# The start of a streaming encoder step on eight cores: values ahead of all queries, value weights in row halves, another order of transfers and evacuations

## Chip, cores and metric

The kernel runs on the 8 cores of one Trainium2 chip. Every core computes the same program on its own rows. The metric is device time in microseconds of the slowest core, as the median of three runs.

## What is computed

One inference step of a one-layer encoder, all in float32. The part that matters here is the start:

```
h = x * rsqrt(mean(x*x) + EPS) * g_mix
z = h @ w_in + b_in        # qa | ka va | qb kb vb | forget logits | gates
branch A: windowed attention of qa on ka, va (window of 128 frames)
branch B: attention of qb on kb, vb with decays from the forget logits
x = x + (sigmoid(ga) * (A @ w_oa) + sigmoid(gb) * (B @ w_ob)) @ w_out
x = x + SwiGLU(rmsnorm(x));  y = rmsnorm(x)
```

There are 1024 prompt rows and 64 sample rows of width 1024. Keys and values are needed for all 1088 rows in every core; queries and gates only for the core's own 136 rows (128 of the prompt, 8 of the sample).

## The kernel before

**Weights.** All weights come as chunks of 128 x 1024 floats (512 KB) through a ring of five buffers `w_raw`, in the order of the list `CHUNKS` (lines 61 to 68). SyncE issues them in that order (lines 446 to 460), and waits ahead of each until the chunk that held its buffer is free: a query or gate chunk when its TensorE block is done, a value or key chunk when it has been split (below), an x tile when its rows are split. The order is: queries 0 and 1, four value chunks (`vb`), seven x tiles, queries 2 to 7, gates 0 to 2, `ka`, `va`, four `kb`. The core's own rows `x_first` are issued by ScalarE (line 960), the sample rows `x_smp` by SyncE behind the second value chunk.

**Values and keys.** They are computed nearly exactly: each float operand is split into a rounded high part, which ScalarE makes (`split_hi` line 887 for weights, `high` line 932 for rows), and the rest, which VectorE makes (`split_lo` line 1173, `low` line 1191). `three` (line 540) is the three products of one k step. A `value_block(c, x)` (line 579) is 24 products for one column half c and one tile of rows x (x = 0 the core's own rows, 1 the sample rows, 2 to 8 the others). Half c uses the value chunks 2c and 2c+1, each of which holds 128 columns for all eight k steps. The forget weights (`wf_raw`, 8 more columns of half 0) are transferred by GpSimd once the first query chunk has landed (line 475).

**Norm.** h is scaled with g_mix first; the root of the mean square is applied afterwards. For each tile ScalarE squares (`square`, line 919), VectorE adds the eight parts up (`summed`, line 1177), TensorE sums over partitions (`statistics`, line 571, one column), ScalarE takes the root (`token_root`), VectorE inverts it. GpSimd multiplies each later x tile with g_mix (line 488), once ScalarE has squared it. In ScalarE's program `square(2)` stands behind `token_root(1)` (lines 980 and 981), so behind `statistics(1)` of TensorE.

**Queries and gates.** They are single float32 products, 8 to a block (`own_block`, line 544). Query blocks 0 and 1 run ahead of the values on rows that aren't normalised yet, and VectorE multiplies their results by the inverse root (`query`, line 1204). VectorE then normalises `h_own` (line 1259), and query blocks 2 to 7 and gates 0 to 2 follow the last value block, on banks 0 to 2 of PSUM in turn. ScalarE evacuates them (`queries`, line 896): query 7 stands behind the high split of `ka` there:

```
            for i in range(2, 7):
                queries(i)
            split_hi(CH["ka", 0])
            queries(7)
            split_hi(CH["va", 0])
            gate(GATES_TURNOVER[0])
```

Gate 2 uses the bank of query 7. Then TensorE turns the inverse roots (line 626), and the key blocks begin (`key_block`, line 560), with `ka` first. The attention, the merge and the feed-forward part follow; the change doesn't touch them.

Of the kernel before, what the change touches and what calls it, by code (L numbers as in the profile page):

```python
# [13 lines left out]
P = 128  # L14
# [45 lines left out]
Q_FIRST = 2  # L60
QUERY = [("qb", j) for j in range(4)] + [("qa", j) for j in range(4)]
CHUNKS = QUERY[:Q_FIRST] + [("vb", j) for j in range(4)] + [("x", t) for t in range(7)] + QUERY[Q_FIRST:]
# [39 lines left out]
for _j in range(Q_FIRST):  # L102
    DENSE.append((("q", _j), _j, "dve"))
# [4 lines left out]
for _j in range(Q_FIRST, 8):  # L108
    DENSE.append((("q", _j), _j % 3, "act"))
# [97 lines left out]
def build_program():  # L207
# [33 lines left out]
    with ExitStack() as ctx:  # L241
# [74 lines left out]
        q_tmp = place("q_tmp", [P, 4, OWN], at=V0)  # L316
# [70 lines left out]
        xg_ready, q_taken = new_sem("xg_ready"), new_sem("q_taken")  # L387
# [33 lines left out]
        def half_of(t, i):  # L421
            name = CHUNKS[i]
            if name[0] == "vb":
                at, n = V_COLS[name[1] // 2]
                return t[:, at:at + KD * n].rearrange("p (k n) -> p k n", k=KD)[:, :, P * (name[1] % 2):P * (name[1] % 2) + P]
            at = 1024 * (SPLIT_INDEX[i] % PARTS)
            return t[:, at:at + 1024].rearrange("p (k n) -> p k n", k=KD)

# [17 lines left out]
        @block.sync  # L446
        def _(sp):
            sp.dma_start(par[:, :], par_d).then_inc(par_landed, 16)
            for i in range(N_CHUNKS):
                if SLOT_HELD[i] is not None:  # L450
                    sp.wait_ge(*raw_free(SLOT_HELD[i]))
                elif i >= WIDE_FROM:

                    sp.wait_ge(pe_dense, EVENT[LAST_BEFORE])
                src = x_d[CHUNKS[i][1]] if CHUNKS[i][0] == "x" else wts_d[i]
                sp.dma_start(w_raw[:, RAW_SLOT[i], :], src).then_inc(landed[RAW_SLOT[i]], 16)
                if i == CH["vb", 1]:
# [12 lines left out]
            sp.wait_ge(y_stored, 16 * 2)  # L470
# [3 lines left out]
        def _(g):  # L474
            g.wait_ge(*landed_at(CH["qb", 0]))
            g.dma_start(wf_raw[:, :, :], wf_d.rearrange("p (k h) -> p k h", k=KD)).then_inc(wf_landed, 16)
            g.wait_ge(*landed_at(CH["vb", 1]))
# [5 lines left out]
            for t in range(7):  # L483
                tile = k8(w_raw, RAW_SLOT[CH["x", t]])
                g.wait_ge(squared, t + 3)
                if t == 0:
                    g.wait_ge(par_landed, 16)
                nc.gpsimd.tensor_tensor(tile, tile, par[:, PAR["g_mix"]:PAR["g_mix"] + KD].unsqueeze(2).broadcast_to([P, KD, P]), ALU.mult).then_inc(tile_scaled, 1)
# [40 lines left out]
        def _(pe):  # L529
# [61 lines left out]
            def query_block(i, ready=None):  # L591
                own_block(GROUP_AT["q", i], CH[QUERY[i]], h_own, ready=ready)
# [12 lines left out]
            value_block(0, 1)  # L605
            parts_ready(CH["vb", 3])
            value_block(1, 0)
# [7 lines left out]
            for i in range(Q_FIRST, 8):  # L615
                query_block(i)
# [269 lines left out]
        def _(a):  # L886
            def split_hi(i):
# [6 lines left out]
                nc.scalar.copy(half_of(w_hi, i), k8(w_raw, RAW_SLOT[i])).then_inc(hi_done, 1)  # L894

            def queries(i):
# [3 lines left out]
                if i < Q_FIRST:  # L900
                    a.wait_ge(emptied["dve"], EMPTIED[n][1])
                    src = q_tmp[:, p, :]
                else:
                    a.wait_ge(pe_dense, EVENT["q", i])
                    src = ps[:, DENSE[n][1], 0:OWN]
# [6 lines left out]
                last.then_inc(q_taken if i < Q_FIRST else emptied["act"], 1)  # L912
# [19 lines left out]
            def high(x):  # L932
                c0, w = TILE[ORDER[x]]
                if x == 0:
                    a.wait_ge(xg_ready, KD)
                    src = h_own[:, :, 0:P]
                elif x == 1:
                    a.wait_ge(smp_scaled, 1)
                    src = x_smp[:, :, :]
# [62 lines left out]
            gate(GATES_TURNOVER[1])  # L1002
            gate(GATES_TURNOVER[2])
# [157 lines left out]
        def _(v):  # L1161
# [11 lines left out]
            def split_lo(i):  # L1173
                v.wait_ge(hi_done, SPLIT_INDEX[i] + 1)
                nc.vector.tensor_tensor(half_of(w_lo, i), k8(w_raw, RAW_SLOT[i]), half_of(w_hi, i).bitcast(F32), ALU.subtract).then_inc(lo_done, 1)  # L1175
# [15 lines left out]
            def low(x):  # L1191

                c0, w = TILE[ORDER[x]]
                src = h_own[:, :, 0:P] if x == 0 else x_smp[:, :, :] if x == 1 else k8(w_raw, RAW_SLOT[CH["x", ORDER[x]]])
# [8 lines left out]

            def query(i):

                n = GROUP_AT["q", i]
                v.wait_ge(pe_dense, EVENT["q", i])
                if i >= 4:
                    v.wait_ge(q_taken, i - 3)
                nc.vector.tensor_tensor(q_tmp[:, i % 4, :], ps[:, DENSE[n][1], 0:OWN], inverse[:, :], ALU.mult).then_inc(emptied["dve"], 1)  # L1210
# [34 lines left out]
            split_lo(CH["vb", 0])  # L1245
# [3 lines left out]
            query(0)  # L1249
            split_lo(CH["vb", 1])  # L1250
            v.wait_ge(wf_hi_done, 1)
            nc.vector.tensor_tensor(v_part(w_lo, 0)[:, :, 2 * P:2 * P + HEADS], wf_raw[:, :, :], v_part(w_hi, 0)[:, :, 2 * P:2 * P + HEADS].bitcast(F32), ALU.subtract).then_inc(wf_ready, 1)  # L1252
            token_inverse(0)
            summed(1)
            nc.vector.tensor_tensor(x_smp[:, :, :], x_smp[:, :, :], par[:, PAR["g_mix"]:PAR["g_mix"] + KD].unsqueeze(2).broadcast_to([P, KD, DEC]), ALU.mult).then_inc(smp_scaled, 1)
            query(1)
            low(1)
            v.wait_ge(emptied["dve"], EMPTIED[GROUP_AT["q", 1]][1])
            nc.vector.tensor_tensor(h_own[:, :, :], h_own[:, :, :], inverse[:, :].unsqueeze(1).broadcast_to([P, KD, OWN]), ALU.mult).then_inc(own_scaled, 1)
            split_lo(CH["vb", 2])  # L1260
            split_lo(CH["vb", 3])
            token_inverse(1)
            v.wait_ge(q_taken, Q_FIRST)
# [15 lines left out]
            values_taken(1, 1)  # L1279
            for x in range(2, 9):  # L1280
# [291 lines left out]
def weight_stream(w_in, w_oa, w_ob, w_out, w_gu, w_down, cache_k, cache_v):  # L1572
# [16 lines left out]
    for j in range(4):  # L1589
        s[CH["vb", j]] = tiles(w_in, VB + P * j)  # L1590
# [114 lines left out]
```

## Time and profile before

| | us |
|---|---|
| runs | 390.91, 392.77, 389.94; median 390.91 |
| the profiled execution | 391.21 |
| spans of its cores 0 to 7 | 387.2, 387.2, 388.8, 389.6, 388.1, 386.3, 388.0, 384.1 |
| core 3, the slowest: TensorE busy | 365.8 (94%) |
| VectorE, ScalarE, GpSimd busy | 164.4, 104.6, 32.2 |

The profiled execution takes 1.6 us more than the span of its slowest core, from its first to its last instruction. All times below are counted from the first instruction of a core. A busy TensorE share of 94% leaves 24 us in which it did nothing; the table doesn't tell where.

### The profile page before, as it was taken

What the parts mean: (1) busy time and instruction counts of PE and PEld (TensorE: products, weight loads), DVE (VectorE), ACT (ScalarE), POOL (GpSimd) and SP (SyncE); (2) the same over time, 40 slices, a digit from 0 to 9 for tenths busy, and PEclk for the clock granted to TensorE, in tenths of its full rate; (3) what the DMA queues carried; (4) which work ended last, traced back from release to release, by engine and by line L of the source; (5) the groups of instructions that cost most, each with busy time, mean ns of one, the idle gap of its engine ahead of it and who ended that gap; (6) DMA issues with size and microseconds to landing.
All of it is one profiled execution on the core that took longest, in us unless ns stands there. A gap on an engine that the chain in (4) does not pass through costs nothing.

```text
span 389.6 us, 8230 instructions; the slowest of 8 cores (384.1 to 389.6 us)
## 1 busy us (share of the span) xinstructions
PE 365.8 (94%) x3085; PEld 349.3 (90%) x3085; DVE 164.4 (42%) x346; ACT 104.6 (27%) x223; POOL 32.2 (8%) x45
## 2 busy tenths in 40 slices
PE   1699999997999999999989999999999999999993
PEld 1599999997999999877768889999999999999992
DVE  6499989603317896425461214323222122111113
ACT  3464331136312336435444140113000000110000
POOL 0134250000100000710000000010000000000000
PEclk9989999998999999999999999999999999999997
DMA  7883237075500000799996399999999999998101
GB/s 206 294 216 115 80 101 230 6 243 183 218 0 2 0 3 1 196 342 284 317 343 220 111 262 328 329 344 341 290 325 293 283 291 277 285 286 282 59 2 58
DMA packets 22039, 78.33 MB, mean 201 GB/s; under 512 B 2856, under 2 KB 2984, under 8 KB 21864
## 3 DMA queue, kind: packets, MB, share of 16 engines
q1 hardware_dynamic: 20736, 73.91, 60.6%
q0 software_dynamic: 1120, 3.34, 3.0%
q8 instruction: 26, 0.43, 0.4%
q10 hardware_dynamic: 144, 0.56, 0.4%
q14 instruction: 13, 0.11, 0.1%
HBM read 76.18 MB, written 1.61 MB: 200 GB/s over the span
## 4 chain that ended last, share of the span: by engine, by line
PE 89%; DMA 4%; issue 2%; DVE 2%; ACT 1%; SPq 0%; DVEq 0%; ACTq 0%
PE ps L554 37%; PE ps L879 10%; PE ps L541 10%; PE ps L543 9%; PE ps L542 9%; DMA w_raw<-weights 4%; PE ps L700 2%; PE ps L669 2%; PE ps L728 2%; PE ps L776 1%; PE ps L835 1%; PE ps L722 1%; PE ps L626 1%; PE ps L816 0%; PE ps L657 0%
## 5 line engine op out<-in xcount | busy, mean ns | idle before, releaser
L554 PE MATMUL ps<-h,w_raw 128*128 128x136 f32 x704 | 81.9, 279 | 0.0
L554 PEld LDWEIGHTS ps<-h,w_raw 128*128 128x128 f32 x704 | 81.7, 190 | 0.0
L554 PE MATMUL ps<-h_own,w_raw 128*128 128x136 f32 x384 | 51.5, 294 | 11.0 <-DMA w_raw<-weights 8.2
L554 PEld LDWEIGHTS ps<-h_own,w_raw 128*128 128x128 f32 x384 | 49.2, 203 | 12.5 <-issue 12.3
L541 PE MATMUL ps<-w_hi,h_hi 128*128 128x264 f32 (+3 forms) x144 | 42.2, 293 | 3.4 <-DVE w_lo L1252 3.4
L543 PE MATMUL ps<-w_hi,h_lo 128*128 128x264 f32 (+3 forms) x144 | 41.4, 288 | 0.0
L542 PE MATMUL ps<-w_lo,h_hi 128*128 128x264 f32 (+3 forms) x144 | 41.3, 287 | 0.0
L879 PE MATMUL ps<-act,w_raw 128*128 128x136 f32 x352 | 40.9, 279 | 0.0
L879 PEld LDWEIGHTS ps<-act,w_raw 128*128 128x128 f32 x352 | 40.8, 190 | 0.0
L541 PE MATMUL ps<-h_hi,w_hi 128*128 128x384 f32 (+1 forms) x112 | 36.8, 328 | 0.0
L542 PE MATMUL ps<-h_lo,w_hi 128*128 128x384 f32 (+1 forms) x112 | 36.5, 326 | 0.0
L543 PE MATMUL ps<-h_hi,w_lo 128*128 128x384 f32 (+1 forms) x112 | 36.5, 326 | 0.0
L541 PEld LDWEIGHTS ps<-w_hi,h_hi 128*128 128x128 f32 (+1 forms) x144 | 26.9, 187 | 3.7 <-issue 3.7
L542 PEld LDWEIGHTS ps<-w_lo,h_hi 128*128 128x128 f32 (+1 forms) x144 | 27.0, 187 | 0.0
L543 PEld LDWEIGHTS ps<-w_hi,h_lo 128*128 128x128 f32 (+1 forms) x144 | 26.9, 187 | 0.0
L1152 ACT ACTIVATE silu_a<-silu_in 128x136 f32<-128x136 f32 x22 | 6.9, 316 | 65.3 <-DVE silu_in L1534 65.3
L1175 DVE TENSOR_TENSOR w_lo<-w_raw,w_hi 128x1024 fp32r<-128x1024 f32 x10 | 12.1, 1223 | 24.4 <-ACT w_hi L894 24.4
L541 PEld LDWEIGHTS ps<-h_hi,w_hi 128*128 128x128 f32 x112 | 21.0, 188 | 0.5 <-issue 0.3
L542 PEld LDWEIGHTS ps<-h_lo,w_hi 128*128 128x128 f32 x112 | 21.0, 188 | 0.0
L543 PEld LDWEIGHTS ps<-h_hi,w_lo 128*128 128x128 f32 x112 | 21.0, 188 | 0.0
L1534 DVE TENSOR_TENSOR up<-ps,rms 128x136 f32<-128x136 f32 x22 | 6.6, 299 | 32.5 <-PE ps L554 32.4
L1541 DVE TENSOR_TENSOR x<-ps,x 128x136 f32<-128x136 f32 x8 | 2.4, 300 | 35.1 <-PE ps L879 35.1
(249 smaller groups left out, 460.5 us busy)
## 6 DMA issues: line engine op xcount, KB each, us to landing
w_raw<-weights SPq DMA_DIRECT2D x132, 512.0 KB, 6.5
w_raw<-x_tiles SPq DMA_DIRECT2D x7, 512.0 KB, 4.5
window_bias_sb<-window_bias POOLq DMA_DIRECT2D x1, 1024.0 KB, 5.3
x_first<-x_own ACTq DMA_DIRECT2D x1, 544.0 KB, 4.8
x_own_sb<-x_own POOLq DMA_DIRECT2D x1, 544.0 KB, 11.6
y<-y_sb SPq DMA_DIRECT2D x2, 272.0 KB, 2.2
bv_rows<-b_values POOLq DMA_DIRECT2D x1, 260.0 KB, 6.5
x_smp<-x_sample_rows SPq DMA_DIRECT2D x1, 256.0 KB, 12.0
```

The source lines that it names most:

```text
L541: nc.tensor.matmul(out, l_hi, r_hi, start=start, stop=False)
L542: nc.tensor.matmul(out, l_hi, r_lo, start=False, stop=False)
L543: return nc.tensor.matmul(out, l_lo, r_hi, start=False, stop=stop)
L554: last = nc.tensor.matmul(ps[:, DENSE[n][1], 0:OWN] if out is None else out, w[:, k, :], x[:, y, 0:OWN], start=y == 0, stop=y == len(kts) - 1)
L626: last = nc.tensor.matmul(ps[:, DENSE[n][1], P * (t % 4):P * (t % 4) + w], inv_tok[0:w, t:t + 1].broadcast_to([w, P]), ident[0:w, 0:w], st ...
L669: nc.tensor.matmul(ps[:, 2 * e + c, :], qb[rows, p, :], k_t[rows, p, cols], start=True, stop=False)
L700: last = nc.tensor.transpose(ps[:, 4 + half, P * x:P * x + P], src, ident)
L728: last = nc.tensor.matmul(ps[rows, PV_BANK[v], 0:P], v_tok[:, kt, dims], src[:, 256 * kt + P * e:256 * kt + P * e + P], start=kt == 0, sto ...
L879: last = nc.tensor.matmul(ps[:, DENSE[n][1], 0:OWN], k8(w_raw, RAW_SLOT[i])[:, t % 8, :], act[:, k, :], start=k == 0, stop=k == NFF - 1)
L1152: nc.scalar.activation(silu_a[:, j % 2, :], silu_in[:, j % 2, :], ACT.Silu).then_inc(silu_ready, 1)
L1175: nc.vector.tensor_tensor(half_of(w_lo, i), k8(w_raw, RAW_SLOT[i]), half_of(w_hi, i).bitcast(F32), ALU.subtract).then_inc(lo_done, 1)
L1534: nc.vector.tensor_tensor(dst[:, j % 2, :], ps[:, DENSE[n][1], 0:OWN], rms[:, 1, :], ALU.mult).then_inc(emptied["dve"], 1)
```

## The change

- No query block runs ahead of the values. The value chunks lead `CHUNKS`, the x tiles follow, and all eight queries come behind them. All eight query blocks stand behind the last value block, on the normalised `h_own`, and are evacuated by ScalarE straight from PSUM; `query`, `q_tmp` and `q_taken` are gone.
- A value chunk now holds 256 columns for four k steps (a row half) instead of 128 columns for eight. `value_block(c, 0)` waits for its chunk ahead of k steps 0 and 4, instead of for both ahead of the first.
- SyncE issues `x_first` ahead of all chunks; the small table `par` goes to ScalarE's queue. The forget weights are issued by GpSimd at once.
- `high(0)` is made straight from `x_first` with g_mix as the scale, in eight instructions, ahead of `square(0)`. GpSimd scales the sample rows, into a tile of its own.
- The order of ScalarE and VectorE at the start follows the values; `h_own` is normalised behind the first four value evacuations.
- ScalarE evacuates all queries and gate 0 ahead of the split of `ka`.
- `statistics(0)` and `statistics(1)` each stand one value block later, and `square(2)` still stands behind `token_root(1)`.

```
-CHUNKS = QUERY[:Q_FIRST] + [("vb", j) for j in range(4)] + [("x", t) for t in range(7)] + QUERY[Q_FIRST:]
+CHUNKS = [("vb", j) for j in range(4)] + [("x", t) for t in range(7)] + QUERY
...
-for _j in range(Q_FIRST, 8):
+for _j in range(8):
     DENSE.append((("q", _j), _j % 3, "act"))
...
         def _(sp):
-            sp.dma_start(par[:, :], par_d).then_inc(par_landed, 16)
+            sp.dma_start(x_first[:, :, :], xown_d.rearrange("p (k n) -> p k n", k=KD)).then_inc(own_landed, 16)
...
         def _(g):
-            g.wait_ge(*landed_at(CH["qb", 0]))
             g.dma_start(wf_raw[:, :, :], ...).then_inc(wf_landed, 16)
-            g.wait_ge(*landed_at(CH["vb", 1]))
+            g.wait_ge(par_landed, 16)
+            g.wait_ge(smp_landed, 16)
+            nc.gpsimd.tensor_tensor(smp_scaled_x[:, :, :], x_smp[:, :, :], par[...], ALU.mult).then_inc(smp_scaled, 1)
...
                 for k in range(KD):
+                    if x == 0 and k % 4 == 0:
+                        parts_ready(CH["vb", 2 * c + k // 4])
...
-            query_block(0, xg_ready)
+            pe.wait_ge(wf_ready, 1)
+            value_block(0, 0)
             pe.wait_ge(sums_ready, 1)
             nc.tensor.matmul(ps[:, 3, 0:OWN], ones[:, :], own_sum[:, :], start=True, stop=True).then_inc(own_spread, 1)
-            query_block(1)
+            value_block(0, 1)
             pe.wait_ge(root_ready, 1)
             statistics(0)
-
-            parts_ready(CH["vb", 1])
-            pe.wait_ge(wf_ready, 1)
-            value_block(0, 0)
+            value_block(1, 0)
             statistics(1)
-            value_block(0, 1)
-            parts_ready(CH["vb", 3])
-            value_block(1, 0)
             value_block(1, 1)
...
-            a.dma_start(x_first[:, :, :], xown_d.rearrange("p (k n) -> p k n", k=KD)).then_inc(own_landed, 16)
+            a.dma_start(par[:, :], par_d).then_inc(par_landed, 16)
             a.wait_ge(one_filled, 1)
             nc.scalar.activation(root_tok[:, 15:16], one[:, :], ACT.Square)
+            high(0)
+            a.wait_ge(wf_landed, 16)
+            nc.scalar.copy(v_part(w_hi, 0)[:, :, 2 * P:2 * P + HEADS], wf_raw[:, :, :]).then_inc(wf_hi_done, 1)
+            split_hi(CH["vb", 0])
+            split_hi(CH["vb", 1])
             square(0)
-            high(0)
-            split_hi(CH["vb", 0])
+            high(1)
+            square(1)
+            split_hi(CH["vb", 2])
             a.wait_ge(own_spread, 1)
...
+            split_hi(CH["vb", 3])
             token_root(0)
-            a.wait_ge(bias_scaled, 1)
-            queries(0)
-            square(1)
-            high(1)
-            queries(1)
-            split_hi(CH["vb", 2])
-            split_hi(CH["vb", 3])
             token_root(1)
             square(2)
...
-            for i in range(2, 7):
+            a.wait_ge(bias_scaled, 1)
+            for i in range(8):
                 queries(i)
+            gate(GATES_TURNOVER[0])
             split_hi(CH["ka", 0])
-            queries(7)
+            gate(GATES_TURNOVER[1])
             split_hi(CH["va", 0])
-            gate(GATES_TURNOVER[0])
+            gate(GATES_TURNOVER[2])
             split_hi(CH["kb", 0])
...
                 nc.vector.tensor_scalar(h_own[:, k, :], x_first[:, k, :], ...).then_inc(xg_ready, 1)
+            v.wait_ge(xg_ready, KD)
+            low(0)
+            v.wait_ge(wf_hi_done, 1)
+            nc.vector.tensor_tensor(v_part(w_lo, 0)[:, :, 2 * P:2 * P + HEADS], wf_raw[:, :, :], ...).then_inc(wf_ready, 1)
+            split_lo(CH["vb", 0])
+            split_lo(CH["vb", 1])
             summed(0)
-            low(0)
+            low(1)
+            summed(1)
+            split_lo(CH["vb", 2])
+            split_lo(CH["vb", 3])
...
             values_taken(1, 1)
+            nc.vector.tensor_tensor(h_own[:, :, :], h_own[:, :, :], inverse[:, :]..., ALU.mult).then_inc(own_scaled, 1)
             for x in range(2, 9):
```

## Rows read from the trace of the kernel before

Columns of the stage view: stretch in us, its length, then for each engine the busy us and the count of instructions (TensorE, its weight loads, VectorE, ScalarE, GpSimd), the granted clock of TensorE, the DMA share and GB/s. Columns in order of time: start, us, engine, line, what.

**Rows 1.** Core 3 by stages: busy time and count by engine, granted clock

```profile
18.90:32.60 13.70, 13.61 (x98) 13.14 (x98) 12.41 (x18) 8.48 (x13) 4.84 (x3) 0.88 0.69 180
32.60:74.70 42.10, 42.07 (x352) 42.10 (x353) 37.48 (x57) 10.85 (x19) 10.15 (x7) 1.00 0.39 117
74.70:97.90 23.20, 20.51 (x164) 20.15 (x162) 4.30 (x5) 10.45 (x27) 0.00 (x0) 0.93 0.56 182
97.90:389.60 291.70, 282.56 (x2440) 267.09 (x2439) 98.98 (x241) 67.24 (x154) 14.73 (x28) 0.99 0.67 213
```

**Rows 2.** What TensorE waited for in core 3, whole span

```profile
PE ps L541 <- DVE w_lo L1252: 3.4, 1, 3.4
PE ps L554 <- ACT qa_s L911: 2.7, 1, 2.7
```

**Rows 3.** Landing of the second weight transfer: core 3, then core 2

```profile
L456 SPq DMA_DIRECT2D w_raw<-weights x1: 422/422/422, 2.0 to 2.0; - x1
...
DMA to landing us min/median/max: 7.6/7.6/7.6
...
DMA to landing us min/median/max: 9.6/9.6/9.6
```

**Rows 4.** Order of time, core 3, start: TensorE, ScalarE and VectorE

```profile
8.21 3.96 PE L554 MATMUL ps<-h_own,w_raw 128*128 128x136 f32 x16 [8.21 <-DMA w_raw<-weights]
11.96 0.66 PE L596 MATMUL ps<-own_sum,ones 128*128 128x136 f32 x2
...
13.66 1.04 ACT L894 CAST w_hi<-w_raw 128x1024 fp32r<-128x1024 f32 x1 [4.90 <-DMA w_raw<-weights]
...
7.55 0.72 DVE L1182 TENSOR_TENSOR sq<-sq 128x544 f32<-128x544 f32 x1
...
8.92 0.30 DVE L1189 TENSOR_TENSOR own_sum<-sq 128x136 f32<-128x136 f32 x1
...
14.81 1.23 DVE L1175 TENSOR_TENSOR w_lo<-w_raw,w_hi 128x1024 fp32r<-128x1024 f32 x1 [4.38 <-ACT w_hi L894]
```

**Rows 5.** Matmuls of line 554, core 3: before 12.2 us and 76 to 84

```profile
L554 PE MATMUL ps<-h_own,w_raw x16: 434/434/565, 8.2 to 11.7; 128*128 128x136 f32 x16
...
L554 PE MATMUL ps<-h_own,w_raw x72: 279/279/279, 75.7 to 83.9; 128*128 128x136 f32 x72
```

**Rows 6.** Order of time, core 3: from x tile 0 to its value block

```profile
24.52 2.00 ACT L930 ACTIVATE sq<-w_raw 128x1024 f32<-128x1024 f32 x2
...
25.78 4.25 POOL L488 TENSOR_TENSOR w_raw<-w_raw,par 128x1024 f32<-128x1024 f32 x2 [8.79 <-ACT sq L930]
...
25.96 2.31 DVE L1182 TENSOR_TENSOR sq<-sq 128x512 f32<-128x512 f32 x1
...
30.63 1.22 DVE L1196 TENSOR_TENSOR h_lo<-w_raw,h_hi 128x1024 fp32r<-128x1024 f32 x1
...
35.30 1.22 DVE L1196 TENSOR_TENSOR h_lo<-w_raw,h_hi 128x1024 fp32r<-128x1024 f32 x1
...
32.63 0.36 PE L541 MATMUL ps<-w_hi,h_hi 128*128 128x264 f32 x1
```

**Rows 7.** VectorE's first addition while GpSimd is idle, core 3

```profile
60.79 0.69 DVE L1182 TENSOR_TENSOR sq<-sq 128x512 f32<-128x512 f32 x1
```

**Rows 8.** Order of time, core 2: first value block of x tile 0

```profile
32.56 0.36 PE L541 MATMUL ps<-w_hi,h_hi 128*128 128x264 f32 x1 [0.74 <-DVE v_tok L1222]
```

**Rows 9.** The chain that ended last, core 3, 80 to 98 us

```profile
84.07 5.98 DMA w_raw<-weights
...
91.20 0.37 ACT qa L906
...
95.77 2.15 PE ps L626 x18
```

**Rows 10.** Granted clock in short stretches, core 3

```profile
91.80:95.20 3.40, 2.96 (x13) 2.99 (x14) 2.37 (x3) 2.92 (x5) 0.00 (x0) 0.50 0.63 227
```

**Rows 11.** Core 2 by stages

```profile
74.60:97.30 22.70, 20.68 (x163) 20.34 (x161) 4.74 (x7) 10.81 (x28) 0.00 (x0) 0.92 0.71 212
```

More of the change, by code:

```diff
@@ L101 @@
 DENSE = []
-for _j in range(Q_FIRST):
-    DENSE.append((("q", _j), _j, "dve"))
 V_BLOCKS = [(0, 0), (0, 1), (1, 0), (1, 1)] + [(_c, _n) for _n in range(2, 9) for _c in range(2)]
@@ L315, in build_program @@
         assert KV0 + 4 * KD * (3 * OWN + DEC) + 4 * OWN + 4 * 3 * P <= V0
-        q_tmp = place("q_tmp", [P, 4, OWN], at=V0)
+        smp_scaled_x = place("smp_scaled_x", [P, KD, DEC], at=V0)
         wf_raw = place("wf_raw", [P, KD, HEADS], at=V0 + 4 * 4 * OWN)
@@ L386, in build_program @@
         window_landed, clf_landed = new_sem("window_landed"), new_sem("clf_landed")
-        xg_ready, q_taken = new_sem("xg_ready"), new_sem("q_taken")
+        xg_ready = new_sem("xg_ready")
         wf_hi_done, wf_ready = new_sem("wf_hi_done"), new_sem("wf_ready")
@@ L424, in half_of, with raw_part @@
                 at, n = V_COLS[name[1] // 2]
-                return t[:, at:at + KD * n].rearrange("p (k n) -> p k n", k=KD)[:, :, P * (name[1] % 2):P * (name[1] % 2) + P]
+                return t[:, at:at + KD * n].rearrange("p (k n) -> p k n", k=KD)[:, 4 * (name[1] % 2):4 * (name[1] % 2) + 4, 0:2 * P]
             at = 1024 * (SPLIT_INDEX[i] % PARTS)
             return t[:, at:at + 1024].rearrange("p (k n) -> p k n", k=KD)
+        def raw_part(i):
+            if CHUNKS[i][0] == "vb":
+                return w_raw[:, RAW_SLOT[i], :].rearrange("p (k n) -> p k n", k=4)
+            return k8(w_raw, RAW_SLOT[i])
         def v_part(t, c):
@@ L474, in _ @@
         def _(g):
-            g.wait_ge(*landed_at(CH["qb", 0]))
             g.dma_start(wf_raw[:, :, :], wf_d.rearrange("p (k h) -> p k h", k=KD)).then_inc(wf_landed, 16)
-            g.wait_ge(*landed_at(CH["vb", 1]))
+            g.wait_ge(par_landed, 16)
+            g.wait_ge(smp_landed, 16)
+            nc.gpsimd.tensor_tensor(smp_scaled_x[:, :, :], x_smp[:, :, :], par[:, PAR["g_mix"]:PAR["g_mix"] + KD].unsqueeze(2).broadcast_to([P, KD, DEC]), ALU.mult).then_inc(smp_scaled, 1)
             g.dma_start(bv_rows[:, :], bv_d.broadcast_to([P, 512 + HEADS])).then_inc(bv_landed, 16)
@@ L614, in _ @@
             pe.wait_ge(own_scaled, 1)
-            for i in range(Q_FIRST, 8):
-                query_block(i)
+            for i in range(8):
+                own_block(GROUP_AT["q", i], CH[QUERY[i]], h_own)
             for j in GATES_TURNOVER:
@@ L893, in split_hi @@
                 a.wait_ge(*landed_at(i))
-                nc.scalar.copy(half_of(w_hi, i), k8(w_raw, RAW_SLOT[i])).then_inc(hi_done, 1)
+                nc.scalar.copy(half_of(w_hi, i), raw_part(i)).then_inc(hi_done, 1)
             def queries(i):
@@ L899, in queries @@
                 n = GROUP_AT["q", i]
[L900 to L905, printed above, removed]
+                a.wait_ge(pe_dense, EVENT["q", i])
+                src = ps[:, DENSE[n][1], 0:OWN]
                 nc.scalar.activation((qb, qa)[i // 4][:, p, :], src[:, 0:OWN_P], ACT.Identity, bias=b_q[:, i:i + 1], scale=SCALE)
@@ L911, in queries @@
                     last = nc.scalar.activation(out, src[rows, OWN_P:OWN], ACT.Identity, bias=b_q[rows, i:i + 1], scale=SCALE)
-                last.then_inc(q_taken if i < Q_FIRST else emptied["act"], 1)
+                last.then_inc(emptied["act"], 1)
             def gate(j):
@@ L934, in high @@
                 if x == 0:
-                    a.wait_ge(xg_ready, KD)
-                    src = h_own[:, :, 0:P]
-                elif x == 1:
+                    a.wait_ge(par_landed, 16)
+                    a.wait_ge(own_landed, 16)
+                    for k in range(KD):
+                        last = nc.scalar.activation(h_hi[:, k, c0:c0 + w], x_first[:, k, 0:P], ACT.Copy, scale=par[:, PAR["g_mix"] + k:PAR["g_mix"] + k + 1])
+                    last.then_inc(h_hi_done, 1)
+                    return
+                if x == 1:
                     a.wait_ge(smp_scaled, 1)
-                    src = x_smp[:, :, :]
+                    src = smp_scaled_x[:, :, :]
                 else:
@@ L993, in _ @@
                 token_root(x)
-            for i in range(2, 7):
+            a.wait_ge(bias_scaled, 1)
+            for i in range(8):
                 queries(i)
+            gate(GATES_TURNOVER[0])
             split_hi(CH["ka", 0])
-            queries(7)
+            gate(GATES_TURNOVER[1])
             split_hi(CH["va", 0])
-            gate(GATES_TURNOVER[0])
+            gate(GATES_TURNOVER[2])
             split_hi(CH["kb", 0])
-            gate(GATES_TURNOVER[1])
-            gate(GATES_TURNOVER[2])
             a.wait_ge(exp_in, 1)
@@ L1174, in split_lo @@
                 v.wait_ge(hi_done, SPLIT_INDEX[i] + 1)
-                nc.vector.tensor_tensor(half_of(w_lo, i), k8(w_raw, RAW_SLOT[i]), half_of(w_hi, i).bitcast(F32), ALU.subtract).then_inc(lo_done, 1)
+                nc.vector.tensor_tensor(half_of(w_lo, i), raw_part(i), half_of(w_hi, i).bitcast(F32), ALU.subtract).then_inc(lo_done, 1)
             def summed(x):
@@ L1193, in low @@
                 c0, w = TILE[ORDER[x]]
-                src = h_own[:, :, 0:P] if x == 0 else x_smp[:, :, :] if x == 1 else k8(w_raw, RAW_SLOT[CH["x", ORDER[x]]])
+                src = h_own[:, :, 0:P] if x == 0 else smp_scaled_x[:, :, :] if x == 1 else k8(w_raw, RAW_SLOT[CH["x", ORDER[x]]])
                 v.wait_ge(h_hi_done, x + 1)
@@ L1202, in token_inverse @@
                 nc.vector.reciprocal(inv_tok[0:w, t:t + 1], root_tok[0:w, t:t + 1]).then_inc(inv_ready, 1)
[L1204 to L1210, printed above, removed]
             def values_taken(c, x):
@@ L1241, in _ @@
                 nc.vector.tensor_scalar(h_own[:, k, :], x_first[:, k, :], par[:, PAR["g_mix"] + k:PAR["g_mix"] + k + 1], None, ALU.mult).then_inc(xg_ready, 1)
-            summed(0)
-            low(0)
+            v.wait_ge(xg_ready, KD)
+            low(0)
+            v.wait_ge(wf_hi_done, 1)
+            nc.vector.tensor_tensor(v_part(w_lo, 0)[:, :, 2 * P:2 * P + HEADS], wf_raw[:, :, :], v_part(w_hi, 0)[:, :, 2 * P:2 * P + HEADS].bitcast(F32), ALU.subtract).then_inc(wf_ready, 1)
+            split_lo(CH["vb", 0])
+            split_lo(CH["vb", 1])
+            summed(0)
+            low(1)
+            summed(1)
+            split_lo(CH["vb", 2])
+            split_lo(CH["vb", 3])
+            token_inverse(0)
             nc.vector.tensor_scalar(b_q[:, :], par[:, PAR["b_q"]:PAR["b_q"] + 8], SCALE, None, ALU.mult).then_inc(bias_scaled, 1)
-            split_lo(CH["vb", 0])
             v.wait_ge(root_ready, 1)
@@ L1248, in _ @@
             v.wait_ge(inverted, 1)
[L1249 to L1261, printed above, removed]
             token_inverse(1)
-            v.wait_ge(q_taken, Q_FIRST)
             v.wait_ge(bv_landed, 16)
@@ L1279, in _ @@
             values_taken(1, 1)
+            nc.vector.tensor_tensor(h_own[:, :, :], h_own[:, :, :], inverse[:, :].unsqueeze(1).broadcast_to([P, KD, OWN]), ALU.mult).then_inc(own_scaled, 1)
             for x in range(2, 9):
@@ L1589, in weight_stream @@
     for j in range(4):
-        s[CH["vb", j]] = tiles(w_in, VB + P * j)
+        columns = w_in[512 * (j % 2):512 * (j % 2) + 512, VB + 256 * (j // 2):VB + 256 * (j // 2) + 256]
+        s[CH["vb", j]] = columns.reshape(4, P, 256).transpose(1, 0, 2).reshape(P, 8, P)
     for j in range(NFF):
```

9 lines of the change are left out of this document (removed).

## The prediction

> **What bounds the kernel now.** I read the stages of the slowest core first, then TensorE's waits, then the order of time around each wait. In core 3 TensorE is busy for 42.07 of the 42.10 us of the value stage for the x tiles, and for 282.56 of the 291.70 us behind the start of the key blocks [rows 1]. So after 97.9 us nothing changes but the start time. What can move lies ahead: the wait of 8.2 us for the first weights [rows 4], 3.4 us ahead of the first value block and 2.7 us ahead of gate 2 [rows 2]. Of these, 3.4 and 2.7 end on VectorE's low parts and on the evacuation of query 7. The first eight matmuls of line 554 (16 records) take 3.96 us [rows 4], the later ones half of that: 434 ns against 279 for one record [rows 5], and a whole block of 16 records at the full rate is 1.86 us (8.2 us from the first to the last of 72 [rows 5]).
>
> The queries ahead of the values stand in time in which no value weight has landed. Taking them away frees nothing by itself; it moves 2 x 1.86 = 3.7 us of TensorE behind the values. So I follow two points: the start of the first value block of x tile 0 (32.63 us in core 3, 32.56 in core 2 [rows 6, 8]), behind which the value stage runs at TensorE's rate, and the start of the key blocks (97.9 and 97.3 [rows 1, 11]).
>
> **Part 1: up to x tile 0.** The two halves of the value weights for column half 0 now land where query chunks 0 and 1 landed, since as many bytes stand ahead of them. Call the landing of the second V1: 2.0 + 7.6 = 9.6 us in core 3, 2.0 + 9.6 = 11.6 in core 2 [rows 3]. From there:
>
> - `high(0)` is eight instructions now, between 1.04 for the same columns in one [rows 4] and 8 x 0.37 = 3.0 [rows 9]. The own rows stand ahead of the first chunk, which lands at 8.2 [rows 4], so I cost it at nothing; if they land with that chunk, the weights' parts start 3.0 late and V1 + 2.4 becomes V1 + 5.0. GpSimd's other transfers (`b_values`, the masks, the cached decays) now queue behind its wait for the sample rows, but are first wanted behind the rows of tile 0: nothing.
> - High part 1.04, low part 1.23 [rows 4], with the hand-overs 2.4 us: V1 + 2.4.
> - GpSimd now scales the sample rows, 512 columns. A tile of 1024 takes it 4.25 / 2 = 2.1 us [rows 6], so about 1.05. While it works, VectorE's additions stop: the first one took 2.31 us beside it and 0.69 without [rows 6, 7]. The sample rows land just behind V1, so one of VectorE's steps (the low part, or the sum behind it) waits. I take 1.05; bounds 0 and 2.1. The Trainium skill, "SBUF — State Buffer", Who interferes with whom, says that an instruction of VectorE with two SBUF inputs and one of GpSimd that reads SBUF exclude each other, and whichever starts first keeps the other out to its end. By that rule it is the full 1.05 whichever comes first; were there no such rule the sum would be 1.05 us lower.
> - `summed(0)` 1.67 us (7.55 to 9.22 [rows 4]): V1 + 5.1.
> - TensorE meanwhile does value block (0, 0): at the full rate 3.0 us (42.1 / 14 blocks [rows 1]). It starts cold as the first query block did [rows 5], in two halves, and ends about V1 + 5.8; the sum over partitions, 0.66 [rows 4], brings V1 + 6.5. The granted clock in that stretch is recorded as full, and by this record it would be V1 + 5.8. The Trainium skill, "TensorE: Matmul & The Clock Gate", What's actually happening, says that the throttled state is the default and that activity releases it; by that rule the first block is cold here too, and the doubled matmul times in the trace agree.
> - Blocks (0, 1) and (1, 0) with the statistics: 6.0, V1 + 12.5. `statistics(1)` used to stand behind one value block and now stands behind three; `token_root(1)` and so `square(2)` wait for it: V1 + 12.8. This is what eats the early start.
> - From `square(2)` to the block of tile 0: 24.52 to 32.63 [rows 6], 8.1 us: squares, GpSimd on two tiles in a row (4.25), VectorE stopped beside it, the low part (ends 31.85), and the evacuation of bank 4. V1 + 20.9.
>
> The result is 30.5 us in core 3 (2.1 earlier) and 32.5 in core 2 (0.1 earlier). Core 3 started its values late since its third chunk was late; the third chunk no longer matters in the new order.
>
> TensorE ends block (1, 1) at V1 + 15.5 and then idles for about 5 us where it idled for at most 0.8 (core 2, [rows 8]). Behind both longer pauses of core 3 the granted clock fell to 0.5, and one such stretch is 3.4 us long [rows 10] (the average of 0.88 over 18.9 to 32.6 us [rows 1] holds the other); it costs half its length, 1.7 us, if TensorE has work throughout, and nothing if it falls into the pause. I take half of it, 0.85.
>
> **Part 2: the values of the x tiles.** 42.1 us of TensorE either way [rows 1]. VectorE is busy for 37.5 of them, and gets 1.28 us more (the scaling of `h_own`, 1088 columns, by the 1.22 of 1024 columns [rows 6]). Its low parts are ready 0.8 us ahead of the block of tile 0 and 2.1 us ahead of tile 1's (36.5 against 32.63 + 6.0 [rows 6]), and the scaling comes behind that one. Cost 0, cover 2 us or more.
>
> **Part 3: queries, gates, turning.** Now 8 + 3 blocks: 11 x 1.86 = 20.4, plus the inverse roots 2.15 [rows 9]: 22.6 us. Before it was 9 x 1.86 = 16.7, the 2.7 of waiting, the half clock behind it and 2.15: 23.2 in core 3, 22.7 in core 2 [rows 1, 11]. Gate 2 no longer waits: query 7 is evacuated as soon as it is done. What is late next is `ka`. Its transfer is issued when query 6 is done, 7 x 1.86 = 13.0 us into the stage; it takes 6.0 [rows 9], and 2.4 for both parts: 21.4, or 1.2 ahead of its use. So the two added blocks fill time in which TensorE waited for `ka`'s bytes through ScalarE. Gain 0.5 us in core 3, 0.1 in core 2. Gates 1 and 2, evacuated behind the splits of `ka` and `va`, leave banks that are wanted later; the transfers of queries 5 to 7 run at one per block as before.
>
> **The sum.** Core 3: -2.1 + 0.85 + 0 - 0.6 = -1.9, so 387.7. Core 2 (span 388.8 before): -0.1 + 0.85 - 0.1 = +0.65, so 389.5. The slowest core moves from 389.6 to 389.5: -0.1. The profiled execution took 391.21 and the median is 390.91, 0.3 below it; from the median, 390.8. A measurement of this kernel tells about 1%, 3.9 us, from no change.
>
> **The rivals.**
>
> 1. *The early part pays* (0.20). GpSimd's scaling hits nothing (-1.05), the pause swallows the slow clock (-0.85), and leading with the own rows brings V1 forward by about 1 us, since `x_first` shared the bandwidth with the first chunk. All three: -3, 387.9. For it: rows 3 differ by 2 us between cores, so landings are loose. Against: the bytes ahead of V1 are the same.
> 2. *The two query blocks aren't covered* (0.13), the case on the other side. If `ka` takes more than 22.6 - 13.0 - 2.4 = 7.2 us from issue, TensorE waits for it behind all gates. Against it stands 6.0 [rows 9]; for it, transfers are issued back to back for longer, and the earliest ones needed 7.6 and 9.6 [rows 3]. At 9.6 it is +2.4, with the full slow clock (+0.85 more) +3.2: 394.0.
> 3. *VectorE becomes the bound of the value stage* (0.07). It is busy for 89% of it [rows 1]; if the scaling falls beside GpSimd's work it costs 1.28 + 2, and beyond the slack of 2 us the tiles are late: +1.3 to +2, 392.5.
>
> That the change doesn't reach the values at all, so that core 3 too starts tile 0 no earlier, is 0.85 - 0.6 = +0.3, 391.2, and lies inside the forecast.
>
> **Chances.** The forecast has 0.60, the rivals 0.20, 0.13 and 0.07. The forecast's own range is 388.9 to 392.7 (the scaling 0 to 2.1, the clock 0 to 1.7). Leaving out the outer ends of rivals 1 and 2 gives 387.8 to 393.6. Faster by over 1% (below 387.0) needs rival 1 and more: 0.09. Slower by over 1% (above 394.8) needs rival 2 with a late landing: 0.09. Within 1%: 0.82.
>
> **What would show it.** Right: no wait ahead of gate 2; a pause of 4 to 5 us of TensorE ahead of the first value block of tile 0, ended by VectorE's low part; the first value block of the kernel at 9.5 to 12 us in two halves with doubled matmul times; 22.6 us from the last value to `ka`; the first block of tile 0 within 1 us of 32 in the slowest core. Wrong: that block earlier than 30 in most cores (then `square(2)` didn't hang on `statistics(1)`, or V1 came earlier), a wait for low parts of `ka` behind the gates, or pauses at every x tile.

## The result, and the profile after

The changed kernel takes 393.04 us (median of 20 runs) against 390.94 before (20 runs); the ratio is 1.0049, with a 95% interval of 1.0035 to 1.0063. It is slower by 2.1 us, where 0.1 us faster was forecast. Both lie within the 1% called "no change", but the runs are many enough to tell them apart. Three of the changed kernel's runs (411.8 to 449.1 us) fell into a slower state that executions of most kernels here fall into now and then; all ratios, and the medians of the experiments below, are of the other runs alone, by which this kernel takes 392.96.

The stages of the slowest core, now core 0 (columns as in [rows 1]): from its first value block to that of x tile 0, the value stage, the queries with the gates, and the rest.

```profile
13.10:33.20 20.10, 15.07 (x102) 14.44 (x102) 14.43 (x22) 10.56 (x14) 7.59 (x7) 0.97 0.51 162
33.20:77.90 44.70, 44.63 (x351) 44.66 (x352) 36.97 (x58) 10.98 (x19) 10.05 (x7) 0.94 0.31 110
77.90:100.40 22.50, 22.50 (x195) 22.32 (x193) 1.94 (x4) 9.16 (x29) 0.00 (x0) 1.00 0.73 227
100.40:391.40 291.00, 282.35 (x2440) 267.18 (x2439) 101.33 (x243) 70.12 (x158) 14.73 (x28) 0.99 0.66 214
```

Against [rows 1], the value stage is 2.6 us longer although TensorE does the same 336 value products and never stops in it; its clock is the difference (0.94 against 1.00). The stage of the queries has eleven blocks instead of nine and yet takes 0.7 us less (22.50 against 23.20), since TensorE is busy for all of it. What TensorE waited for in core 0 (the answer to [rows 2]):

```profile
PE ps L542 <- DVE w_lo L1166: 13.2, 1, 13.2
PE ps L542 <- DVE v_tok L1205: 5.0, 1, 5.0
```

The first is the wait for the first value weights. The waits of 3.4 and 2.7 us are gone, and one of 5.0 has come, ahead of the block of x tile 0. The clock around it, core 0:

```profile
28.20:32.20 4.00, 0.05 (x1) 0.00 (x0) 3.90 (x3) 1.80 (x2) 3.00 (x2) 1.00 0.00 0
32.20:39.00 6.80, 5.74 (x27) 5.76 (x27) 6.59 (x12) 1.23 (x2) 1.90 (x1) 0.50 0.32 103
39.00:41.00 2.00, 2.00 (x18) 2.00 (x19) 1.44 (x4) 1.61 (x3) 0.14 (x1) 1.00 0.45 178
```

TensorE pauses from 28.3 to 33.3 and then works for 5.7 us at half clock: its products start 0.22 us apart there instead of 0.12. Half of 5.7 would be 2.9 us; the stage is 2.6 longer. ScalarE's `square(2)` stands behind `token_root(1)`, which had waited 2.90 us for the second statistics; the chain that ended last then shows what the pause waits for (the first row is ScalarE's own, the others are the chain):

```profile
25.41 0.26 ACT L943 ACTIVATE root_tok<-ps,eps 64x1 f32<-64x1 f32 x1 [2.90 <-PE ps L578]
...
25.57 1.05 ACT sq L920
26.72 0.70 DVE sq L1173
27.51 1.94 DVE sq L1175
29.55 0.80 DVE tile_sum L1180
30.88 0.39 issue
31.27 1.21 DVE h_lo L1187
32.62 0.40 DVE v_tok L1205
```

The addition of 1.94 us (0.43 without GpSimd beside it) and the one behind it stand there for GpSimd's two tiles, as in [rows 6].

To compare without the luck of one core, this table has the mean over all eight cores of each profiled execution, worked out from the start of the same matmuls in the traces. "Start" is the first value product, "tile 0" the first of x tile 0, "values" the end of the value stage, "ka" the first key product.

| us, mean of 8 cores | start | start to tile 0 | tile 0 to values | values to ka | ka to end | end |
|---|---|---|---|---|---|---|
| before | 17.5 | 14.0 | 42.1 | 22.3 | 291.6 | 387.4 |
| after | 11.8 | 19.7 | 44.5 | 22.5 | 291.1 | 389.5 |
| filled pause | 11.7 | 19.4 | 42.1 | 22.7 | 291.1 | 386.9 |
| early squares | 11.8 | 17.8 | 43.8 | 22.5 | 291.2 | 387.1 |
| old evacuation | 12.0 | 19.5 | 44.5 | 26.3 | 291.2 | 393.5 |
| before, new evacuation | 17.4 | 14.2 | 42.1 | 18.8 | 291.4 | 383.9 |
| early low part | 11.9 | 15.3 | 42.1 | 22.5 | 291.4 | 383.2 |
| params lead | 12.0 | 19.8 | 44.5 | 22.5 | 291.1 | 389.8 |
| column chunks | 13.8 | 19.8 | 44.6 | 22.5 | 291.3 | 392.1 |
| after, warm start | 12.1 | 19.0 | 44.5 | 22.5 | 291.0 | 389.1 |
| early low part, warm start | 12.1 | 14.9 | 42.1 | 22.5 | 291.2 | 382.7 |

The change starts the values 5.7 us earlier and gives all of it back before tile 0 (17.5 + 14.0 = 31.5, 11.8 + 19.7 = 31.5); then 2.4 us go to the slow clock.

### The profile page after: what moved, and what is told of

Same layout as the page of the kernel before. It is cut to its first block, busy times and chain, and to the rows that moved or that the text cites. A ratio compares the mean times of both kernels' runs of the same rounds, so it can differ in the third digit from the quotient of the medians.

```text
span 391.4 us, 8225 instructions; the slowest of 8 cores (387.3 to 391.4 us)
## 1 busy us (share of the span) xinstructions
PE 364.6 (93%) x3085; PEld 348.6 (89%) x3085; DVE 162.1 (41%) x343; ACT 106.0 (27%) x230; POOL 33.3 (9%) x46
## 4 chain that ended last, share of the span: by engine, by line
PE 91%; DVE 3%; DMA 2%; ACT 2%; issue 2%; DVEq 0%; ACTq 0%
PE ps L555 39%; PE ps L873 10%; PE ps L542 10%; PE ps L544 9%; PE ps L543 9%; PE ps L694 2%; PE ps L663 2%; PE ps L722 2%; DMA par<-params 2%; PE ps L770 1%; PE ps L829 1%; ACT h_hi L928 1%; PE ps L716 1%; PE ps L621 1%; DVE sq L1175 0%
## 5 line engine op out<-in xcount | busy, mean ns | idle before, releaser
L542 PE MATMUL ps<-w_hi,h_hi 128*128 128x264 f32 (+3 forms) x144 | 44.1, 306 | 18.2 <-DVE w_lo L1166 13.2
L555 PE MATMUL ps<-h_own,w_raw 128*128 128x136 f32 x384 | 47.1, 281 | 0.1
L555 PEld LDWEIGHTS ps<-h_own,w_raw 128*128 128x128 f32 x384 | 45.3, 190 | 1.4 <-issue 1.2
L542 PEld LDWEIGHTS ps<-w_hi,h_hi 128*128 128x128 f32 (+1 forms) x144 | 28.5, 198 | 18.7 <-issue 18.7
L544 PE MATMUL ps<-w_hi,h_lo 128*128 128x264 f32 (+3 forms) x144 | 42.8, 297 | 0.0
L543 PE MATMUL ps<-w_lo,h_hi 128*128 128x264 f32 (+3 forms) x144 | 42.7, 297 | 0.0
L543 PEld LDWEIGHTS ps<-w_lo,h_hi 128*128 128x128 f32 (+1 forms) x144 | 28.5, 198 | 0.0
L544 PEld LDWEIGHTS ps<-w_hi,h_lo 128*128 128x128 f32 (+1 forms) x144 | 28.4, 197 | 0.0
L1513 DVE TENSOR_TENSOR up<-ps,rms 128x136 f32<-128x136 f32 x22 | 6.6, 299 | 32.5 <-PE ps L555 32.4
```

The costliest lines, as they stand in the source:

```text
L542: nc.tensor.matmul(out, l_hi, r_hi, start=start, stop=False)
L543: nc.tensor.matmul(out, l_hi, r_lo, start=False, stop=False)
L544: return nc.tensor.matmul(out, l_lo, r_hi, start=False, stop=stop)
L555: last = nc.tensor.matmul(ps[:, DENSE[n][1], 0:OWN] if out is None else out, w[:, k, :], x[:, y, 0:OWN], start=y == 0, stop=y == len(kts) - 1)
L1513: nc.vector.tensor_tensor(dst[:, j % 2, :], ps[:, DENSE[n][1], 0:OWN], rms[:, 1, :], ALU.mult).then_inc(emptied["dve"], 1)
```

## The experiments

All times are medians, to be compared with 392.96 us of the kernel after; each ratio is to runs of the kernel before on the same chip.

**1. The pause filled.** Between value blocks (1, 1) and (0, 2) TensorE does 20 products whose results nobody uses:

```
             value_block(1, 1)
+            for _ in range(20):
+                nc.tensor.matmul(ps[:, 0, 0:OWN], ones[:, :], own_sum[:, :], start=True, stop=True)
             for x in range(2, 9):
```

> The kernel after, with 20 float32 products of 128x136 (4.6 us of TensorE, results unused) put into its pause of 5.0 us between value block (1, 1) and the first value block of x tile 0. Theory (the slow clock is what the change lost): no stretch at half clock behind the pause, tile 0's block starts where it did, the value stage is shorter by the 2.9 us that 5.7 us at half clock cost, total 2 to 3 us below the kernel after, so about 390 to 391, the same as before. Rival (VectorE, with 1.28 us more to do and every tile prepared later, sets the pace of the value stage): the clock stays up and the last value block ends where it did, total unchanged at 393.

390.36 us, ratio 0.9983 (0.9965 to 1.0002). Core 0 in order of time and its value stage:

```profile
25.34 4.79 PE L605 MATMUL ps<-own_sum,ones 128*128 128x136 f32 x40
30.52 0.36 PE L542 MATMUL ps<-w_hi,h_hi 128*128 128x264 f32 x1 [0.38 <-DVE v_tok L1207]
```

```profile
30.50:72.60 42.10, 42.09 (x352) 42.10 (x353) 39.01 (x58) 10.94 (x19) 11.60 (x7) 1.00 0.34 117
```

The clock stays at its upper level, the value stage is back at 42.1 us, and the kernel is 2.6 us faster (390.36 against 392.96) for work that computes nothing. Tile 0's block starts only 0.4 us earlier in the mean, so this isn't where the time comes from. The slow clock is what the change lost, and VectorE, busy for 39.0 of the 42.1 us, is not the bound.

**2. Early squares.** ScalarE squares tiles 0 and 1 ahead of `token_root(1)`, and VectorE's parts are split up:

```
-            token_root(0)
-            token_root(1)
             square(2)
+            token_root(0)
             square(3)
             high(2)
+            token_root(1)
...
             split_lo(CH["vb", 3])
+            summed(2)
             token_inverse(0)
...
             v.wait_ge(inverted, 1)
+            low(2)
             token_inverse(1)
...
-            prepared(2)
```

> The kernel after, with the squares of x tiles 0 and 1 and the preparation of tile 0 put ahead of the wait for statistics(1) on ScalarE and VectorE. Theory (the pause comes from square(2) standing behind token_root(1), which waits for three value blocks): the pause of 5.0 us shrinks below 1.5 us, no half clock behind it, the last value block ends 5 to 8 us earlier, total 385 to 388. Rival (the x tiles land too late or GpSimd and VectorE need the time anyway): tile 0's block starts at most 1.5 us earlier, the half clock stays, total 391 to 393.

390.70 us, ratio 0.9995 (0.9977 to 1.0012): both expectations miss. The pause went from 5.0 to 3.5 to 3.75 us in seven cores, and the clock fell behind it all the same. In core 5 alone it was 1.2 us with no slow clock, and that core's span is 383.6. The low part of tile 0 on VectorE in core 0, with the row of GpSimd's third tile (POOL), then in core 5:

```profile
25.01 1.00 DVE L1240 RECIPROCAL inverse<-root 128x136 f32<-128x136 f32 x1
26.19 2.74 DVE L1187 TENSOR_TENSOR h_lo<-w_raw,h_hi 128x1024 fp32r<-128x1024 f32 x1 [0.17 <-DVE inverse L1240]
25.95 1.89 POOL L489 TENSOR_TENSOR w_raw<-w_raw,par 128x1024 f32<-128x1024 f32 x1 [1.98 <-ACT sq L920]
...
25.25 1.78 DVE L1187 TENSOR_TENSOR h_lo<-w_raw,h_hi 128x1024 fp32r<-128x1024 f32 x1 [0.17 <-DVE inverse L1240]
```

The high part had been ready since 22.8 in core 0. The low part stood behind the inverse roots, and when its turn came GpSimd had begun with the next tile (25.95), so it took 2.74 us instead of 1.22. The Trainium skill, "SBUF — State Buffer", Who interferes with whom, says that of two such instructions the one that starts first keeps the other out; the trace agrees, as the low part ends at 28.93, 1.09 us behind GpSimd's end at 27.84.

**3. Early low part.** The same, with the low part straight behind the sum and the reciprocal moved behind the first four value evacuations:

```
             split_lo(CH["vb", 3])
+            summed(2)
+            low(2)
             token_inverse(0)
+            token_inverse(1)
-            nc.vector.tensor_scalar(b_q[:, :], ...).then_inc(bias_scaled, 1)
-            v.wait_ge(root_ready, 1)
-            nc.vector.reciprocal(inverse[:, :], root[:, :]).then_inc(inverted, 1)
-            v.wait_ge(inverted, 1)
-            token_inverse(1)
...
-            prepared(2)
...
             values_taken(1, 1)
+            nc.vector.tensor_scalar(b_q[:, :], ...).then_inc(bias_scaled, 1)
+            v.wait_ge(root_ready, 1)
+            nc.vector.reciprocal(inverse[:, :], root[:, :]).then_inc(inverted, 1)
+            v.wait_ge(inverted, 1)
```

> The kernel after with the squares of x tiles 0 and 1 ahead of the wait for statistics(1), as in the run before, and now also VectorE's low part of tile 0 straight behind its sum, ahead of the inverse roots (the reciprocal of 136 columns, 1.0 us, moves behind the first four value evacuations). Theory (in the run before, low(2) was issued 1.8 us late and was then shut out by GpSimd's third tile for 1.5 us; that made the pause of 3.7 us and the slow clock): low part done at 25.8 instead of 28.9 in a core like core 0, pause under 1.5 us, no half clock, total 383 to 386. Rival (any pause there is, and VectorE beside GpSimd, cost the same wherever the step stands): pause above 2.5 us and half clock stay, total 389.5 to 391.

386.16 us, ratio 0.9875 (0.9847 to 0.9904), 0.2 us above the theory's range. Core 0, VectorE in order of time, then what TensorE waited for behind its first wait (for the weights):

```profile
25.24 0.29 DVE L1180 TENSOR_TENSOR tile_sum<-sq 128x128 f32<-128x128 f32 x1
25.45 1.22 DVE L1187 TENSOR_TENSOR h_lo<-w_raw,h_hi 128x1024 fp32r<-128x1024 f32 x1
```

```profile
PE ps L722 <- DVE probs_t L1395: 0.9, 1, 0.9
PE ps L856 <- ACT sq L1147: 0.7, 1, 0.7
PE ps L542 <- DVE v_tok L1205: 0.7, 1, 0.7
```

The pause is 0.7 to 0.9 us in all cores, no core has a slow clock behind it, and the value stage takes 42.1. The order of a few short steps on two engines is worth 6.8 us (392.96 against 386.16); in the table 4.3 are the earlier tile 0 and 2.4 the clock.

**4. The old evacuation order** in the kernel after:

```
-            for i in range(8):
+            for i in range(0, 7):
                 queries(i)
-            gate(GATES_TURNOVER[0])
             split_hi(CH["ka", 0])
-            gate(GATES_TURNOVER[1])
+            queries(7)
             split_hi(CH["va", 0])
-            gate(GATES_TURNOVER[2])
+            gate(GATES_TURNOVER[0])
             split_hi(CH["kb", 0])
+            gate(GATES_TURNOVER[1])
+            gate(GATES_TURNOVER[2])
```

> The kernel after, with only the order of the kernel before in ScalarE's evacuations (query 7 behind the split of ka, the gates behind va). Theory (the new order is worth the wait ahead of gate 2): a wait of 2 to 2.7 us ahead of gate 2 returns, with a half clock behind it in most cores, the key blocks start 2.4 to 4 us later, total 395.5 to 397. Rival (with two more query blocks ka lands in time and the order is worth nothing): under 0.5 us.

397.44 us (four runs), ratio 1.0172 (1.0137 to 1.0206): 4.5 us above the kernel after, 0.4 above the theory's upper end. The wait is back (core 0):

```profile
PE ps L555 <- ACT qa_s L901: 2.7, 1, 2.7
```

The stage is 3.8 us longer in the mean (26.3 against 22.5). Five cores (0, 2, 4, 5, 6) had a stretch of 3.4 us at half clock behind the wait, three had none. Core 0, which starts its values last in this kernel and in the kernel after, is one of the five: its stage took 27.1 us (77.70 to 104.77) against 22.5 (77.95 to 100.41), 4.6 more, and it sets the time of the profiled execution. The order of evacuations is worth 3.8 us of the stage in the mean and 4.6 in the slowest core.

**5. The new evacuation order alone**, in the kernel before (the same lines the other way round, with `range(2, 8)`):

> The kernel before, with only the new order of ScalarE's evacuations (all late queries and gate 0 ahead of the split of ka). Theory (the order alone is worth more than the whole change, whose two added query blocks then use it up): the stage from the last value to the first key block shrinks from 23 to about 19 us, total 387 to 388. Rival (ka's bytes are what the stage waits for, whatever the order): TensorE waits as long for the low parts of ka instead of for the bank of gate 2, total 390 to 391.

386.83 us, ratio 0.9888 (0.9864 to 0.9912), just below the theory's range. Core 0 from the last value to `ka`:

```profile
75.00:93.80 18.80, 18.80 (x164) 18.61 (x162) 3.08 (x4) 8.34 (x24) 0.00 (x0) 1.00 0.72 222
```

TensorE doesn't stop in it. 22.3 us have become 18.8, and the kernel after has 22.5: the difference of 3.7 us is the two query blocks, 2 x 1.86. The order of the evacuations alone is worth 4.4 us (1.12% of the kernel before), and the queries that another part sent behind the values used 3.7 of them up.

**6. Params lead**: `par` at the head of SyncE's queue and the own rows on ScalarE's, as before the change.

```
-            sp.dma_start(x_first[:, :, :], ...).then_inc(own_landed, 16)
+            sp.dma_start(par[:, :], par_d).then_inc(par_landed, 16)
...
-            a.dma_start(par[:, :], par_d).then_inc(par_landed, 16)
+            a.dma_start(x_first[:, :, :], ...).then_inc(own_landed, 16)
```

> The kernel after, with the first transfers as in the kernel before: the small table par leads SyncE's queue, the own rows go to ScalarE's. Theory (par, 32 KB in its own queue, lands at 5.1 to 7.8 us behind the own rows instead of at 3.4 to 4.3; since the weights land at 7.2 to 10.3 and are split behind the rows, it costs little): total within 0.6 us of the kernel after, par back at about 4. Rival (the new lead of the own rows is part of the loss, as ScalarE's eight instructions wait for par): first value block 0.8 to 1.5 us earlier in the slowest core, total 391.5 to 392.3.

393.09 us, ratio 1.0066 (1.0037 to 1.0095), the kernel after again; the start differs by 0.2 us in the mean. The lead of the own rows is worth nothing either way. In core 0 of the kernel after, ScalarE and VectorE did wait for `par`:

```profile
  DMA par<-params: 7.9, 2
```

but the own rows landed at 7.7 there too, and the first weights at 10.3.

**7. Column chunks**: value chunks of 128 columns by eight k steps again, both waited for ahead of the first product.

```
-                    if x == 0 and k % 4 == 0:
-                        parts_ready(CH["vb", 2 * c + k // 4])
+                    if x == 0 and k == 0:
+                        parts_ready(CH["vb", 2 * c + 1])
...
-        columns = w_in[512 * (j % 2):512 * (j % 2) + 512, VB + 256 * (j // 2):VB + 256 * (j // 2) + 256]
-        s[CH["vb", j]] = columns.reshape(4, P, 256).transpose(1, 0, 2).reshape(P, 8, P)
+        s[CH["vb", j]] = tiles(w_in, VB + P * j)
```

> The kernel after, with value chunks of 128 columns for all eight k steps as before, and the first block of each half waiting for both its chunks. Theory (row halves let the first half of value block (0, 0) run cold while the second is split, and all that hangs on statistics(1) shifts with that block): tile 0's block 1.5 to 2.7 us later, total 394.5 to 396. Rival (the sum over the own rows, not value block (0, 0), sets the start of the next block): within 0.7 us of the kernel after.

395.68 us, ratio 1.0120 (1.0092 to 1.0147), 2.7 us above the kernel after. The values start 2.1 us later, and all of it arrives at tile 0 (33.6 against 31.4 in the mean): value block (0, 0) is on the path, and the row halves are worth what was expected.

**8 and 9. A warm start**, in the kernel after and in the version of experiment 3:

```
+            pe.wait_ge(dve_fill, 1)
+            for _ in range(14):
+                nc.tensor.matmul(ps[:, 0, 0:P], ones[:, :], ones[:, :], start=True, stop=True)
             pe.wait_ge(wf_ready, 1)
             value_block(0, 0)
```

> The kernel after, with 14 float32 products of 128x128 on constants (results unused) ahead of the first value block, from about 5 us on, so that TensorE has worked before its first real matmul. Theory (the doubled matmul times at the start of block (0, 0) are a slow clock that work ahead of it ends, and the chain to tile 0 runs through this block): no doubled times in block (0, 0), tile 0's block 1 to 1.5 us earlier, pause of 5.0 us and slow clock behind it unchanged, total 391.5 to 392.3. Rival (the sum over the own rows on VectorE, not block (0, 0), sets the next block): doubled times gone, but tile 0's block and the total within 0.5 us of the kernel after.

> The version with the early preparation of x tile 0, with the same 14 products ahead of the first value block. Theory (with the pause gone, TensorE is busy from its first value block on, and what the first block saves reaches the end if VectorE's preparation of tile 0 doesn't wait): total 384.8 to 385.8 against 386.4. Rival (VectorE's preparation of tile 0 is now what the block of tile 0 waits for, and the saved time becomes a longer pause): pause of 0.7 grows to 1.5 to 2.2 us, total 386 to 386.7.

392.10 us, ratio 1.0023 (0.9997 to 1.0048), and 385.31 us, ratio 0.9856 (0.9821 to 0.9890). The first gained 0.9 us, a total within the theory's range, but tile 0's block came only 0.2 us earlier in the mean of the profiled execution, as the rival says, and its interval overlaps the kernel after's: it doesn't decide. The doubled times were gone in five cores and there in three (3, 4 and 6). The second gained 0.9 too, within the theory's range, but its interval holds experiment 3's ratio. Experiment 9 has the best time of this study, 1.4% below the kernel before. One reason why it gains so little shows in two of its cores, 7 and then 1, from the added products on:

```profile
5.00:10.70 5.70, 5.62 (x28) 5.49 (x28) 1.69 (x8) 1.86 (x7) 0.00 (x0) 1.00 0.92 255
10.70:13.30 2.60, 0.03 (x1) 0.00 (x0) 1.90 (x3) 2.10 (x6) 0.00 (x0) 1.00 1.01 339
13.30:20.00 6.70, 5.96 (x27) 5.99 (x28) 6.15 (x10) 3.68 (x5) 2.76 (x4) 0.50 0.98 275
...
10.70:13.30 2.60, 2.08 (x17) 1.74 (x15) 2.60 (x3) 2.27 (x5) 2.31 (x4) 1.00 1.06 323
13.30:20.00 6.70, 6.57 (x52) 6.32 (x53) 6.28 (x10) 4.40 (x7) 2.40 (x2) 1.00 0.92 281
```

In core 7 the weights land late, the added products end too early, TensorE pauses for 3.3 us and works at half clock behind it: 27 products in 5.96 us of busy time against 52 in 6.57. Core 7 is the slowest of that execution (385.5), core 1 nearly the fastest (381.3). The length of the pause alone doesn't decide: core 0 had a slow stretch behind 2.2 us, core 2 none behind 2.9.

## Why the prediction was wrong

It was wrong in direction: -0.1 us forecast, +2.1 measured.

- **The step that failed** is the price of the pause behind block (1, 1): "I take half of it, 0.85". The pause itself was forecast (about 5 us; 5.0 measured in every core), with its cause and with the chain that ends it, in which the evacuation of the bank comes last, right behind the low part. Its price was 2.4 us of value stage in the mean (44.5 against 42.1), 2.6 us of the whole kernel by experiment 1. I had read one stretch at half clock of 3.4 us [rows 10] as the size of all, and let half of it fall into the pause; the stretch was 6.8 us here and only the first 1.1 us of it, in core 0, fell into the pause. With 2.4 in place of 0.85 the sum for core 2 is +2.2, which gives 391.0 us, 1.4 above the slowest core before (389.6); the slowest core of the profile after took 391.4. So this term makes most of the error, and a later start of tile 0's block in the slowest core (next point) makes much of the rest.
- **Up to tile 0**: forecast 30.5 in core 3 and 32.5 in core 2, measured 30.7 and 31.8. From V1 on I had 20.9 us; in core 0 it was 33.3 - 13.2 = 20.1. Of the terms, the sum over partitions was too large (the next block follows 0.14 us behind its start, not 0.66), the stretch from `square(2)` to the block of tile 0 took 7.7 us and not 8.1, and GpSimd's scaling, which lengthened VectorE's low part to 1.67 us, cost it 0.45, not 1.05. The slowest core was another one, core 0, whose second chunk was issued at 2.0 and took 11.2 us: 13.2, 1.6 us later than the 11.6 that I had taken as the slowest. The two errors partly cancel: tile 0's block started at 33.3 there, 0.8 later than forecast and outside the "within 1 us of 32" that I had named as a sign, as was the first value block (13.2, not 9.5 to 12).
- **The cold first block**, read from doubled times where the record says 1.00, was right: the first 21 products of core 0 follow each other at 0.22 us, not 0.12, and with products ahead of the block (experiment 8) the doubling is gone in five cores.
- **Value stage on VectorE**: cost 0, right; behind tile 0's first block it never ended a wait of that stage.
- **Queries and gates**: 22.6 forecast, 22.5 measured in the mean and without a wait. What I didn't do is to price the parts of the change by themselves. Experiment 5 shows that the order of evacuations alone saves 3.5 us of the stage; the forecast spent it on the two query blocks in the same line of the sum, and so never showed that the rest of the change costs 6 us (393.04 against 386.83).
- **The rivals**: 1 (GpSimd in nobody's way, the clock swallowed) didn't occur, 2 (`ka` late) neither, 3 (VectorE) is excluded by experiment 1. The mechanism that decided was inside my own forecast.

Not settled: why the longer pause mostly brings the longer stretch, and not always: the pause of 5.0 us stands also in experiments 4, 6, 7 and 8, and two of their 32 cores had a stretch of 3.4 us behind it instead of 6.8. In the kernel after, the stretch began 1.0 to 2.3 us ahead of the pause's end in all eight cores. In the kernel before, the one around the wait at gate 2 began 0.45 us ahead of its end in core 3 and 1.35 us behind it in core 1. Pauses of set lengths were not tried.

## What to carry to other kernels

An earlier start of an engine is worth nothing until the next thing it needs comes earlier too; follow the chain to the second consumer (here `square(2)` behind a statistic behind three blocks) before counting it. Price a pause of TensorE at its length plus the full clock loss that the trace shows behind one, and allow for more where the pause will be longer than any in the trace: here 3.4 us at half clock became 6.8. Price each part of a bundle alone: the part that pays may be a few moved lines, and another part may spend it.

## What the runs showed of the hardware

Stretches of the granted clock at its lower level (0.50) came in two lengths in these runs, 3.4 and 6.8 us. Behind the pauses of 1.5 to 2.8 us ahead of gate 2, in the kernel before, they were 3.4 us long in five cores and absent in three (cores 0, 6 and 7, with pauses of 2.7, 2.5 and 1.5 us). Behind the pauses of 3.5 to 3.75 us of experiment 2 (seven cores), four had 3.4 and three 6.8. Behind the pause of 5.0 us all eight cores of the kernel after had 6.8, and behind the pauses of 0.7 to 0.9 us of experiment 3 none had any. And a wait for an engine that is shut out by another can hide in the length of an instruction: the low part of 1.22 us took 2.74 when GpSimd had started first, with no wait in any view.
